# Own preparation reordered, and the first two inversion levels on two diagonal 64x64 blocks

### Which function is being tuned?

```python
def rwkv7_scan(r, decay, k, v, a_vec, b_vec, reverse):
    def step(S, inp):
        r_t, w_t, k_t, v_t, a_t, b_t = inp
        sa = jnp.einsum('bhvk,bhk->bhv', S, a_t)
        S = S * w_t[:, :, None, :] + sa[..., None] * b_t[:, :, None, :] + v_t[..., None] * k_t[:, :, None, :]
        return S, jnp.einsum('bhvk,bhk->bhv', S, r_t)
...
    w_log = -jax.nn.softplus(-(w0 + jnp.einsum('btdr,drc->btdc', jnp.tanh(wd), w_up))) - 0.5
    decay = jnp.exp(-jnp.exp(w_log))
    a = jax.nn.sigmoid(a0 + jnp.einsum('btdr,drc->btdc', ad, a_up))
    g = jax.nn.sigmoid(gd) @ g_up
    kk = hs(k * k_k)
    kk = kk / jnp.maximum(jnp.sqrt(jnp.sum(kk * kk, axis=-1, keepdims=True)), 1e-12)
    k_dir = k[:, :, None, :] * (1.0 + (a - 1.0) * k_a)
    for d, rev in enumerate((False, True)):
        y = y + rwkv7_scan(hs(r), hs(decay[:, :, d]), hs(k_dir[:, :, d]), hs(v), -kk, kk * hs(a[:, :, d]), rev)
```

### What does the change do?

The core's own preparation gets a function of its own. Its inputs k, v and r of head pair u+1 are loaded together at the last place of pair u; before, k was loaded at place 0 and v and r at place 5 of the pair that uses them, behind the sends of the 16x16 solutions in SyncE's order. The running sums are centred and the exponentials' operand ("before") is made at places 2 and 3 instead of 8, and most later pieces come one or more places earlier. In levels 0 and 1 of the inversion, where all that is not zero lies in the two diagonal 64x64 blocks, every product of 128x128 becomes two of 64x64, one for each block; T, X and the new tile Zd are half as wide, and the turned copies are products with the identity instead of transposes. The full-width Z is filled at the end of level 1, and its empty corner is cleared by GpSimd.

```diff
+def own_preparation(sem, const, scaled, at, uT, lora, gate, bonus_s, lent):
...
+    dve_prep = Steps(sem("dve_prep"), units(
+        ["kkraw", "cum", "mid", "end", "centre", "before", "kfac", "clamp", "invert", "spread", "kk", "kb", "rb", "kka",
+         "xr", "xa", "bonus", "xb", "xk"]))
+    act_prep = Steps(sem("act_prep"), units(["sig", "square", "al", "norm", "g", "er", "vt", "ea", "eb"]))
+    pool_prep = Steps(sem("pool_prep"), units(["kdir"]))
+    pe_prep = Steps(sem("pe_prep"), units(["xw", "xa", "sumsq", "xg", "turnn", "turnv", "sumrb"]))
...
+    def load(sp, u):
+        for tile, block, loaded in ((k_s, B_RK[u], k_in), (v_s, B_RV[u], v_in), (r_s, B_R[u], r_in)):
+            sp.dma_start(tile, uT[block][:, PRE:N]).then_inc(loaded, 16)
+    def sync_start(sp):
+        load(sp, 0)
+        sp.dma_start(up_s, at["up_own"][0]).then_inc(up_in, 16)
+    def sync_place(sp, u, place):
+        if place == 9 and u + 1 < PAIRS:
+            sp.wait_ge(pe_prep.sem, pe_prep.value(u, "xg"))
+            sp.dma_start(up_s, at["up_own"][u + 1]).then_inc(up_in, 16)
+        if place == 15 and u + 1 < PAIRS:
+            for s in (dve_prep, pool_prep, pe_prep):
+                sp.wait_ge(s.sem, s.whole(u + 1))
+            load(sp, u + 1)
+    def pool_place(pool, u, place):
+        if place == 5:
+            pool.wait_ge(dve_prep.sem, dve_prep.value(u, "kfac"))
+            pool_prep.done(pool.tensor_tensor(each(kd_s), each(kd_s), twice(k_s), ALU.mult), u, "kdir")
...
+        if place == 6:
+            dve_did("before")
+            done(exps(er_s, ((cum_s, -C), (sig_s, C))), "er")
...
+        if place == 0:
+            if u:
+                for s in (dve_prep, act_prep, pool_prep, pe_prep):
+                    dve.wait_ge(s.sem, s.whole(u))
+            dve.wait_ge(k_in, loaded)
+            done(dve.tensor_scalar(kk_s[:, 0:TB], k_s, par_of(K_K, p), None, ALU.mult), "kkraw")
+        if place == 1:
+            act_did("sig")
+            for c in range(2 * CB):
+                t = slice(c * P, (c + 1) * P)
+                ins = dve.tensor_tensor_scan(cum_s[:, t], ones_s[:, :], sig_s[:, t], 0.0, ALU.add, ALU.add)
+            done(ins, "cum")
+        if place == 2:
+            mine("cum")
+            done(dve.tensor_copy(midc_s[:, 0:2 * CB], chunks(cum_s)[:, :, P // 2 - 1]), "mid")
+            mine("mid")
+            done(dve.tensor_tensor(end, chunks(cum_s)[:, :, P - 1], midc_s[:, 0:2 * CB], ALU.subtract), "end")
+            dve.tensor_copy(mid, midc_s[:, 0:2 * CB])
+            mine("end")
+            done(dve.tensor_tensor(chunks(cum_s), chunks(cum_s), midc_s[:, 0:2 * CB].unsqueeze(2).broadcast_to([P, 2 * CB, P]),
+                                   ALU.subtract), "centre")
+        if place == 3:
+            act_did("al")
+            mine("centre")
+            done(dve.scalar_tensor_tensor(out=sig_s[:, :], in0=cum_s[:, :], scalar=-1.0, in1=sig_s[:, :],
+                                          op0=ALU.add, op1=ALU.subtract), "before")
+            done(dve.tensor_scalar(kd_s[:, :], al_s[:, :], half_of(K_A, p), const.ka1[:, p:p + 1], ALU.mult, ALU.add), "kfac")
+        if place == 5:
+            act_did("norm")
+            n = TB // HD
+            done(dve.tensor_scalar(nrm_s[:, 0:n], nrm_s[:, 0:n], 1e-12, None, ALU.max), "clamp")
+            mine("clamp")
+            done(dve.reciprocal(nrm_s[:, 0:n], nrm_s[:, 0:n]), "invert")
+            mine("invert")
+            done(dve.tensor_copy(t_s[:, 0:TB].rearrange("p (a c) -> p a c", c=HD),
+                                 nrm_s[:, 0:n].unsqueeze(2).broadcast_to([P, n, HD])), "spread")
+        if place == 6:
+            pe_did("turnn")
+            done(dve.tensor_tensor(kk_s[:, 0:TB], PR[0], kk_s[:, 0:TB], ALU.mult), "kk")
+        if place == 8:
+            pool_did("kdir")
+            pe_did("sumsq")
+            done(dve.tensor_tensor(sq_s, kd_s[:, side(0)], kd_s[:, side(1)], ALU.add), "kb")
+            mine("kb")
+            dve.wait_ge(r_in, loaded)
+            done(dve.scalar_tensor_tensor(out=sq_s, in0=r_s, scalar=const.rkh[:, p:p + 1], in1=sq_s, op0=ALU.mult, op1=ALU.mult),
+                 "rb")
...
+        if place == 10:
+            dve_did("rb")
+            act_did("vt")
+            done(pe.matmul(PR[1], hs_s[:, :], sq_s, start=True, stop=True), "sumrb")
...
-        self.same, self.eye = a.sb("same", [P, P]), a.sb("eye", [SOLVED, BLOCK * BLOCK])
+        self.same, self.eye = a.sb("same", [P, HD]), a.sb("eye", [SOLVED, BLOCK * BLOCK])
...
-    PREPARE = [0, 2, 3, 4, 5, 6, 7, 8, 9, 10, 11, 12, 13, 14]
...
-            for piece, at_place in enumerate(PREPARE):
-                if m < PAIRS and at_place == place:
-                    prepare(m, piece)
+            if m < PAIRS:
+                prepare(m, place)
...
-            level_s = a.sb("level", [P, 2, LEVELS, P])
+            level_s = a.sb("level", [P, 2, END, HD])
...
-            Z, X = ([a.sb(f"{m}{s}", [P, 2, 2 * P]) for s in range(SZ)] for m in "ZX")
-            T = [[a.sb(f"T{i}{d}", [P, 2 * P]) for d in D2] for i in R2]
+            Z = [a.sb(f"Z{s}", [P, 2, 2 * P]) for s in range(SZ)]
+            Zd, X = ([a.sb(f"{m}{s}", [P, 2, P]) for s in range(SZ)] for m in ("Zd", "X"))
+            T = [[a.sb(f"T{i}{d}", [P, P]) for d in D2] for i in R2]
...
-                                pool.wait_ge(pe_scan.sem, pe_scan.value(r - SZ, "u_1"))
+                                pool.wait_ge(pe_level.sem, pe_level.value((r - SZ) // 2, f"X{END - 1}_11"))
                             pool.wait_ge(pool_solve.sem, pool_solve.next)
                             prep.pool_waits(pool)
                             pool_turn.done(pool.tensor_tensor(
-                                Z[r % SZ][:, :, :].rearrange("p d (h b i) -> p (d h) b i", h=2, i=BLOCK),
-                                Zc_s[r % 2][:, :, :].unsqueeze(2).broadcast_to([P, 4, NBLK, BLOCK]),
+                                Zd[r % SZ][:, :, :].rearrange("p d (h b i) -> p (d h) b i", h=2, i=BLOCK),
+                                Zc_s[r % 2][:, :, :].unsqueeze(2).broadcast_to([P, 4, HD // BLOCK, BLOCK]),
                                 same_s[:, :].rearrange("p (b i) -> p b i", i=BLOCK).unsqueeze(1)
-                                .broadcast_to([P, 4, NBLK, BLOCK]), ALU.mult), r, "Z")
+                                .broadcast_to([P, 4, HD // BLOCK, BLOCK]), ALU.mult), r, "Z")
+                            if r in TURNED:
+                                pool.wait_ge(pe_scan.sem, pe_scan.value(r - SZ, "u_1"))
+                                pool.wait_ge(pool_turn.sem, pool_turn.next)
+                                pool.memset(below(r, 1), 0.0).then_inc(cleared, 1)
+                                pool.wait_ge(cleared, SZ + 1 + TURNED.index(r))
...
+                                r = 2 * m + i
+                                if n == END - 1 and r >= SZ:
+                                    act.wait_ge(pe_scan.sem, pe_scan.value(r - SZ, "u_1"))
                                 for d in D2:
                                     act.wait_ge(pe_level.sem, pe_level.value(m, f"Z{n}_{i}{d}"))
-                                    act_level.done(act.activation(Z[(2 * m + i) % SZ][:, d, :], INV[i][d][:, 0:2 * P], ACT.Copy),
-                                                   m, f"Z{n}_{i}{d}")
+                                    turned = INV[i][d][:, 2 * P:3 * P]
+                                    if n == END - 1:
+                                        for q in map(half, R2):
+                                            ins = act.activation(heads(Z[r % SZ][q, d, :])[:, :, q],
+                                                                 turned[q, :].rearrange("p (h n) -> p h n", h=2), ACT.Copy)
+                                    else:
+                                        ins = act.activation(Zd[r % SZ][:, d, :], turned, ACT.Copy)
+                                    act_level.done(ins, m, f"Z{n}_{i}{d}")
...
-                                    mask = level_s[:, direction(r, d), n, :].unsqueeze(1).broadcast_to([P, 2, P])
+                                    mask = level_s[:, direction(r, d), n, :].unsqueeze(1).broadcast_to([P, 2, HD])
+                                    by_head = lambda t: t.rearrange("p (h n) -> p h n", h=2)
                                     dve.wait_ge(pe_level.sem, pe_level.value(m, f"T{n}_{i}{d}"))
-                                    dve_level.done(dve.tensor_tensor(heads(T[i][d][:, :]), heads(bank[:, 0:2 * P]), mask, ALU.mult),
+                                    dve_level.done(dve.tensor_tensor(by_head(T[i][d][:, :]), by_head(bank[:, 0:P]), mask, ALU.mult),
                                                    m, f"T{n}_{i}{d}")
                                 if part == "X":
                                     dve.wait_ge(pe_level.sem, pe_level.value(m, f"X{n}_{i}{d}"))
                                     xs = X[r % SZ][:, d, :]
```

(69 more changed lines are left out.)

133 lines of the change are left out of this document (added).

### Where does the old version spend its time?

How to read it: one execution, slowest core, us unless ns; L and a number is a source line. 1 busy time by engine, 2 the same in 40 slices (tenths; PEclk the granted TensorE clock), 3 DMA queues, 4 the chain that set the end, 5 groups by cost and what they waited for, 6 DMA issues and landing times. The chain is left out here.

```text
span 976.4 us, 16812 instructions; the slowest of 8 cores (961.0 to 976.4 us)
## 1 busy us (share of the span) xinstructions
PE 870.5 (89%) x6646; PEld 804.3 (82%) x6646; DVE 573.8 (59%) x1086; ACT 385.6 (39%) x708; POOL 200.4 (21%) x393
## 2 busy tenths in 40 slices
PE   5999989999388978799899999888999799999995
PEld 4899988989164557788888888888999699999995
DVE  5833584777563146666855654317677776666443
ACT  4512452534230434455333223216454554544431
POOL 4311130222500334243433543100000200000001
PEclk9999997999689988898999999967999799999998
DMA  6515241432400120221121110303656266666551
GB/s 164 150 43 150 102 127 62 139 115 74 124 1 24 30 73 24 55 49 31 30 53 30 30 21 16 138 1 109 197 171 193 88 188 178 184 184 183 180 178 44
DMA packets 58585, 95.99 MB, mean 98 GB/s; under 512 B 26854, under 2 KB 34630, under 8 KB 58380
## 3 DMA queue, kind: packets, MB, share of 16 engines
q1 hardware_dynamic: 58124, 93.86, 32.6%
q0 software_dynamic: 384, 1.07, 0.4%
HBM read 81.65 MB, written 12.47 MB: 96 GB/s over the span
## 5 line engine op out<-in xcount | busy, mean ns | idle before, releaser
L87 PE MATMUL fi_b<-fi_h_hi,fi_whi 128*128 128x256 f32 x480 | 140.1, 292 | 9.1 <-DVE fi_h_lo L2135 9.1
L87 PE MATMUL pr_u_ps<-pr_h_hi,pr_whi 128*128 128x258 f32 x456 | 135.0, 296 | 6.0 <-DVE pr_wlo L847 5.0
L87 PE MATMUL fi_b<-fi_h_hi,fi_wlo 128*128 128x256 f32 x480 | 138.4, 288 | 0.0
L87 PE MATMUL fi_b<-fi_h_lo,fi_whi 128*128 128x256 f32 x480 | 138.3, 288 | 0.0
L87 PE MATMUL pr_u_ps<-pr_h_lo,pr_whi 128*128 128x258 f32 x456 | 130.4, 286 | 0.0
L87 PE MATMUL pr_u_ps<-pr_h_hi,pr_wlo 128*128 128x258 f32 x456 | 130.3, 286 | 0.0
L2125 DVE TENSOR_TENSOR fi_wlo<-spare,fi_whi 128x1024 fp32r<-128x1024 f32 (+1 forms) x100 | 119.3, 1197 | 12.9 <-ACT fi_whi L2029 9.8
L2029 ACT ACTIVATE fi_whi<-spare 128x1024 fp32r<-128x1024 f32 (+1 forms) x100 | 103.2, 1034 | 27.7 <-PE fi_b L87 22.9
L87 PEld LDWEIGHTS fi_b<-fi_h_hi,fi_whi 128*128 128x128 f32 x480 | 94.7, 197 | 10.4 <-issue 5.8
L87 PEld LDWEIGHTS pr_u_ps<-pr_h_hi,pr_whi 128*128 128x128 f32 x456 | 88.0, 193 | 9.0 <-DVE pr_wlo L847 4.4
L87 PEld LDWEIGHTS fi_b<-fi_h_hi,fi_wlo 128*128 128x128 f32 x480 | 94.9, 198 | 0.0
(11 more groups left out here) (335 smaller groups left out, 1988.2 us busy)
## 6 DMA issues: line engine op xcount, KB each, us to landing
spare<-w_rest SPq DMA_DIRECT2D x92, 512.0 KB, 4.0
pr_w<-w_in SPq DMA_DIRECT2D x21, 512.0 KB, 5.0
uT<-branches SPq DMA_DIRECT2D x9, 512.0 KB, 3.0
pp_work<-xT SPq DMA_DIRECT2D x16, 258.0 KB, 4.0
blocks_a<-rf_abk SPq DMA_DIRECT2D x12, 256.0 KB, 2.4
spare<-w_rest SPq DMA_DIRECT2D x8, 384.0 KB, 3.9
blocks_a<-rw_abk SPq DMA_DIRECT2D x8, 256.0 KB, 2.4
rf_abk<-uT SPq DMA_DIRECT2D x13, 128.0 KB, 2.5
```

Of the source, the lines that this page charges most:

```text
L87: mm = pe.matmul(out, w[a](k), x[b](k), start=start and k == 0 and part == 0, stop=stop and k == kt - 1 and part == 2)
```

### How long did it take before?

| | us |
|---|---|
| median of 3 runs | 974.14 (973.29 to 974.57) |
| profiled execution | 978.28 |
| its span, core 1 (slowest; the cores are 961.0 to 976.4) | 976.4 |
| TensorE busy | 870.5 (89%) |
| TensorE weight loads busy | 804.3 (82%) |
| VectorE busy | 573.8 (59%) |
| ScalarE busy | 385.6 (39%) |
| GpSimd busy | 200.4 (21%) |
| mean granted TensorE clock, core 1 | 0.937 |

### Faster or slower?

Faster: a run takes 1.2% less time than it did.

| | before | after |
|---|---|---|
| median of 4 runs each, us | 974.36 (973.29 to 977.64) | 964.0 (960.99 to 965.93) |
| ratio, 95% interval | | 0.9884 (0.9857 to 0.991) |
| span of the profiled execution, slowest core | 976.4 | 963.9 |
| median core of each die | 971.3, 968.1 | 948.4, 948.0 |

The account below looks back on a forecast made before the run. The prediction took TensorE, busy 23.38 of 25 us at full clock, to bound the changed stage. From 974 us it took 20 for the inversion and 7 for the preparation, added 6 for a lower clock: 953 us, range 930 to 972.

Parts of the forecast that it names:

- the inversion's gain: Levels 0 and 1 of the inversion, ten pairs: small passes in place of wide ones save about 20 us.
- what is given back: Lower granted clock, already 0.81 in the preparation's stretch and possibly in other stretches: about 6 us lost.
- longer waits for VectorE's masks: Inversion: TensorE, with shorter work, waits more for VectorE's masks; one reason for expecting far less than 55 us.
- two bounds: Inversion over ten pairs: 13 us saved if small passes do not overlap, 55 us at the overlap ratio seen elsewhere.
- The preparation's term: TensorE's waits for the load of v (4.8 us) and VectorE's product before the bonus sum (5.2): 7 of 10 us gone.

Follow-up runs that it names:

- the second series: Later series of runs of the same two kernels, before and after the whole change, nothing else altered: 980.05 and 959.78 us, ratio 0.9816 (0.9773 to 0.9858).

### Why was the prediction right on the way, and where it missed on the size?

The forecast was 953 us, 21 less than before, from three terms: 20 us from the inversion, 7 from the preparation, 6 given back by a lower clock. Measured were 964.0 us, 10.4 less (20 less in the second series). The range of 930 to 972 held it, and the direction and the inversion's gain were right. The term that was mis-sized is what is given back, and it was sought in the wrong place: a lower clock, above all in the preparation's stretch. There TensorE's time at half clock (the lower of its two levels, 1.2 GHz, worked out from the mean granted clock) fell, from 25.4 to 13.5 us (pairs 0 to 3, mean of the 8 cores). It rose behind them, from 0.0 to 3.0 us in pairs 6 to 8 and from 19.0 to 23.3 in the 48 us from the start of pair 9, and the mean granted clock of the whole program stayed as it was (0.939 and 0.940). The forecast had no term for TensorE's wait for GpSimd's blocks. Of the 27 us of gain the even cores kept 23.5 us (968.1 to 944.6 in the mean) and the odd ones 14.6 (969.8 to 955.2), and in all 8 runs the slowest core was an odd one.

**The main cause of the gain is the shorter list of TensorE in each pair of rounds.** The forecast put a set of 32 small passes between 0.83 and 1.46 us against 2.05 for the 16 wide ones. Measured from start to next start, 32 small passes take 1.08 us and 16 wide ones took 1.84. That is 0.76 us less in each of four sets of a pair, 3.0 in all; the two turned copies take 0.2 us more each (1.08 against 0.88), the two first turns about the same as before (0.52 against 0.49), and the wide passes behind each of the six small sets about 0.1 us more (0.33 against 0.22). The Trainium skill, TensorEngine Tiling (Array Packing), section "Key Properties", says that a change of tiling mode drains the engine; the trace agrees, with that 0.1 us. The sum is 3.0 - 0.4 - 0.1 - 0.6 = 1.9 us, and pairs 4 to 7 became 1.9 to 2.0 us shorter: 25.8, 26.7, 25.5 and 29.8 us became 23.9, 24.8, 23.6 and 27.8. With the old preparation and the new inversion the same four lengths came out, so this is the inversion's own. Over ten pairs the shorter list makes 19 us; 20 were forecast. Part of it was lost again in the last pairs, as told below. The forecast had also reckoned with longer waits for VectorE's masks; in pairs 4 and 5 together TensorE was not busy for 3.0 us, where it had been 3.2. The forecast had it between two bounds, because it did not know whether passes in different quarters of the array overlap. How often the quarter changes is not what decides: with four passes in a row in one quarter in place of two, a set took 1.12 us instead of 1.08. The Trainium skill, TensorE: Matmul & The Clock Gate, section "Part 3: Packing small matmuls — row/col tiling", says that small matmuls on different tiles of the array run at the same time. How much of the low price comes from that is open here: the order changed it by 0.04 us a set, and an arrangement without any change of quarter was not run.

**The preparation's term had about the right size, by another way than forecast.** The forecast took 7 us of standing as gone and nothing else. The new preparation alone took the four pairs in which it lies from 125.5 to 116.4 us (means of the 8 cores) and the time from 980.26 to 974.12. TensorE's waits for the load of v (4.8 us on core 1) and for the product before the bonus sum (5.2) went; waits for the norms came (3.1 us in that run, 5.7 on core 5 of the profiled kernel after), so that in sum it stood only 2.7 us less. The larger part is the clock: 11.4 us at half clock in place of 25.4. At half a microsecond for each, an estimate, that is 7.0 us, and with the 2.7 it makes 9.7 where 9.1 were measured. That 7 us came near is thus partly luck. How a wait and the clock hang together shows on core 1 of the kernel before, behind the wait for v:

```profile
400.29 0.66 PE L497 MATMUL rw_SN<-co_id,rf_abk 128*128 128x128 f32 x2 [4.76 <-DMA rf_abk<-uT]
400.74 3.62 PE L1820 MATMUL rw_INV<-rw_T,rw_Z 128*128 128x128 f32 x16
```

The same 16 passes take 1.95 us in the next pair (at 434.12), and the mean granted clock from 400 to 406 us is 0.50. So this wait cost more than its 4.8 us. That every stretch at half clock in these pairs has such a wait ahead of it is not shown.

The forecast added the two parts up. On the even cores the preparation alone gained 6.1 us (968.1 to 962.0), the inversion alone 10.8 (957.3), both together 23.5. With the inversion alone the load of v was late three times instead of once on core 1 (7.0 us), TensorE ran 29.0 us of the four pairs at half clock, and these gained 3.6 us where 7.6 were due. With both they gained 14.1.

**What was given back: the round trip of GpSimd's blocks has become as long as a pair.** The masked blocks go out to memory (L1664), come in again by block (L1675), are inverted by GpSimd, go out (L1685), come in (L1696) and are expanded (L1888), and TensorE turns the result at the start of a pair. SyncE's transfers of core 5 of the kernel after, and then GpSimd's start, end and expansion for the same blocks:

```profile
546.07 0.52 SPq L1664 DMA_DIRECT2D blocks_a<-rf_abk  x1
550.57 1.76 SPq L1675 DMA_DIRECT2D rf_UL<-blocks_a  x4
565.56 0.32 SPq L1685 DMA_DIRECT2D blocks_z<-rf_Zb  x1
565.92 0.42 SPq L1685 DMA_DIRECT2D blocks_z<-rf_prod  x1
567.60 1.91 SPq L1696 DMA_DIRECT2D rf_Zc<-blocks_z  x4
```

```profile
554.51 0.72 POOL L1739 TENSOR_TENSOR rf_Zb<-rf_UL,rf_eye 64x256 f32<-64x256 f32 x1
564.93 0.60 POOL L1754 COPY rf_prod<-rf_Zb 32x256 f32<-32x256 f32 x1
570.99 1.41 POOL L1888 TENSOR_TENSOR rw_Zd<-rf_Zc,rf_same 128x256 f32<-128x256 f32 x2 [5.46 <-PE rw_INV L2103]
```

From 546.07 to 572.40 us this is 26.3 us, while pairs 4 to 7 now take 23.6 to 27.8 us and took 25.5 to 29.8. (The row names TensorE as the last that GpSimd waited for, but the load of 567.60 can hardly have been there much earlier: on core 0 the expansion that waited for the load began 3.3 us after it was issued, which here would be 570.9 us.) In pair 7 (27.8 us) it still fits; in pair 8 it doesn't. The same step before pair 9, first on core 5 and then on core 0, all engines:

```profile
593.45 2.10 SPq L1696 DMA_DIRECT2D rf_Zc<-blocks_z  x4
...
595.59 0.66 PE L2055 MATMUL rw_FR<-co_id,so_x_own 128*128 128x128 f32 x4
...
598.42 1.40 POOL L1888 TENSOR_TENSOR rw_Zd<-rf_Zc,rf_same 128x256 f32<-128x256 f32 x2 [7.02 <-DMA rf_Zc<-blocks_z]
...
599.28 1.12 PE L2061 MATMUL rw_FR<-co_id,rw_Zd 64*64 64x64 f32 x16 [3.03 <-POOL rw_Zd L1888]
```

```profile
588.14 1.40 POOL L1888 TENSOR_TENSOR rw_Zd<-rf_Zc,rf_same 128x256 f32<-128x256 f32 x2 [6.43 <-PE rw_INV L2082]
...
591.62 0.68 PE L2061 MATMUL rw_FR<-co_id,rw_Zd 64*64 64x64 f32 x16
```

On core 0 the blocks are there 2 us before TensorE wants them. On core 5 TensorE stands 3.03 us, and then the same 16 passes take 1.12 us in place of 0.68: the clock has fallen to its lower level, 1.2 GHz. The windows of that stretch, core 0 and then core 5 (the clock is the third number from the end):

```profile
600.00:625.00 25.00, 22.80 (x265) 21.70 (x262) 5.56 (x22) 6.36 (x24) 0.00 (x0) 0.87 0.01 1
```

```profile
600.00:625.00 25.00, 23.97 (x305) 22.16 (x301) 5.39 (x22) 7.62 (x26) 0.00 (x0) 0.69 0.25 100
```

So the wait costs more than its 3 us. On the odd cores TensorE was not busy for 8.2 us of pairs 6 to 8 and at half clock for 4.4 us (5.4 and 0.0 before). Pairs 6 to 8 sum to 80.5 us on the odd cores and 76.1 on the even ones (means of the profiled kernel), pair 9 with the tail to 48.0 against 45.7, pairs 0 to 3 to 112.2 against 110.7, and the first pass comes 1.4 us later: together the 10 us by which odd cores end later (955.6 and 945.7 us). Before, odd and even cores were 1.7 us apart (969.8 and 968.1), as pairs of 25.5 us left room. That the round trip makes this difference is shown: with three of GpSimd's 14 column steps left out (1.9 us by their lengths) odd and even cores end together, at 946.4 and 946.6 us (3 runs). Why the odd cores' round trip is longer is only argued: the four loads of a transfer in (L1675), two transfers a pair, take SyncE's queue 1.74 to 1.79 us to issue on the odd cores and 1.36 to 1.40 on the even ones in most cases, before the change as after it, and the blocks that core 5 sent at 546.07 us were read in 4.5 us later, where its next ones, like those of core 0, took 2.5. In the last pair the clock took its share on the even cores too: in the 48 us from its start they ran 20.6 us at half clock in the mean (16.8 before) and the odd ones 25.9 (21.1), and this pair with the tail gained nothing (46.5 us before, 46.9 after, medians of the 8 cores).

What stays open is how much of the slowest core's shortfall this is. Without the odd cores' lag the slowest core was still 10 us over the middle one (955.9 against 945.8, means of 3 runs), its time was 960.08 us where the whole kernel after had 959.78, and before the change the slowest was 8 us over the middle (976.6 against 968.6, 15 runs). Fetching the last stage's weights one pair later changed nothing that can be told (962.0 us).

One part of the slowest core's time arises outside the stage of the change. In 12 of 21 runs of the kernel before, two neighbouring cores (0 and 1, 2 and 3, 4 and 5, or 6 and 7) both have a mean granted clock of at most 0.926, where the middle core has about 0.94, and the slowest core is one of them each time: 980.5 us in the mean, against 975.7 in the other 9. In the trace that shows such cores, they run slower ahead of the ten pairs already: in the profiled run of the new preparation alone cores 2 to 7 had 0.85 to 0.86 from 20 to 350 us, cores 0 and 1 had 0.92 to 0.93. Of the 8 runs of the kernel after only 2 have such a pair of cores (964.0 us against 961.2). Among the runs without one the change gives 14.5 us (975.7 to 961.2, 9 and 6 runs), as much as the odd cores gained. In the series that gave 20.3 us, 4 of 6 runs before the change have such cores and none of the 4 after, so a part of its size comes from there. What lowers their clock stays open.

### What carries over to other kernels?

Work out the gain per round from start to next start, and then compare the new round with every other loop that runs beside it: the round trip of GpSimd's blocks through memory, 26.3 us on core 5, had room while the pairs took 25.5 to 29.8 us and began to hold TensorE up at 23.6 to 27.8. Price a wait of TensorE with the clock behind it: the new preparation took 2.7 us of standing from its four pairs and 14.0 us at half clock. For a metric of the slowest core, read the waits on all cores and not on one, since a lag that two cores do not share goes into the time in full. Two changes that shorten and unblock the same stretch need not be worth the sum of what each is worth alone; here they were worth more (23.5 us on the even cores, against 6.1 and 10.8).

### What did the runs show of the hardware?

- A 64x64 f32 pass costs 34 ns where 32 stand together (1.08 us), 35 ns with four in a row in the same quarter, and 41 ns in the last level, where 16 took 0.66 us from start to next start; a wide one costs 115 ns. An eighth of the multiplications takes three tenths of the time. The wide passes behind a small set take 0.33 us a couple in place of 0.22.
- Behind a stand of 3.03 us the clock was at its lower level (16 small passes in 1.12 us for 0.68), with TensorE busy 23.97 us in the window of 25 that follows, at a mean granted clock of 0.69. Behind one of 4.76 us 16 wide passes took 3.62 us in place of 1.95.
- In 12 of 21 runs of the kernel before, two neighbouring cores had a mean granted clock of at most 0.926 together, and one of them was the slowest each time.
- The same SyncE issue of four small loads mostly takes 1.36 to 1.40 us on the even cores and 1.74 to 1.79 on the odd ones, in the kernel before as after; single ones took up to 2.8 us.
